# Gathering the experts' tokens from one float32 copy of the residual, with 16 weight slots

## The diff under test

The two fp32r parts become one float32 copy `hn`, written by ScalarE alone; VectorE's eight subtractions (`rest`) are gone. The selection matrices are float32 too, and a feature group is gathered by two float32 matmuls in place of four fp32r ones. The space of the second part becomes two more weight slots: 16 in all, of which nine, not seven, can be filled during the out projection. `yout` is gone: the last norm writes over `h_res`, its squares go to a scratch `sq_y`, one half-row product to `scaled_h`, and the stores read `h_res`.

```diff
-SLOTS = 14
+SLOTS = 16
...
-        WREG_SLOTS = 7
+        WREG_SLOTS = 9
...
-        hn_hi, _, _ = place("hn_hi", [P, NT, KC, P], F32R, HN_HI)
-        hn_lo, _, HN_END = place("hn_lo", [P, NT, KC, P], F32R, HN_LO)
-        yout = place("yout", [P, NT, D], F32, HN_HI)[0]
+        hn = place("hn", [P, NT, KC, P], F32, HN_HI)[0]
...
+        sq_y = place("sq_y", [P, 4, D // 2], F32, MIX)[0]
...
-        sel = small("sel", [P, NT, QUAD, 2, C], F32R)
+        sel = small("sel", [P, NT, QUAD, 2, C])
...
-            for n, freed in ((7, N_OUT - 2), (9, N_OUT - 1), (10, N_OUT)):
+            for freed, n, after in ((N_OUT - 2, WREG_SLOTS, WREG_SLOTS + 2), (N_OUT - 1, WREG_SLOTS + 2, WREG_SLOTS + 3),
+                                    (N_OUT, WREG_SLOTS + 3, SLOTS)):
                 eng.wait_ge(chunk_done, OUT0 + freed)
-                for m in range(n, {7: 9, 9: 10, 10: SLOTS}[n]):
+                for m in range(n, after):
                     load_static(m)
...
-                eng.dma_start(out_rows[:, t, cs], yout[:, t, cs]).then_inc(out_done, 16)
+                eng.dma_start(out_rows[:, t, cs], h_res[:, t, cs]).then_inc(out_done, 16)
...
-                    eng.activation(hn_hi[:, t, :, qs],
+                    eng.activation(hn[:, t, :, qs],
...
-            def rest(b, t):
-                qs = slice(b * BLOCK // KC, (b + 1) * BLOCK // KC)
-                eng.wait_ge(hn_hi_ready, NT * b + t + 1)
-                eng.tensor_tensor(hn_lo[:, t, :, qs],
-                                  h_res[:, t, b * BLOCK:(b + 1) * BLOCK].rearrange("p (q c) -> p c q", c=KC),
-                                  hn_hi[:, t, :, qs].bitcast(F32), ALU.subtract).then_inc(hn_lo_ready, 1)
...
-                eng.scalar_tensor_tensor(out=yout[:, t, cs], in0=h_res[:, t, cs], scalar=stat[:, YRS + t:YRS + t + 1],
+                eng.scalar_tensor_tensor(out=h_res[:, t, cs], in0=h_res[:, t, cs], scalar=stat[:, YRS + t:YRS + t + 1],
...
-            eng.wait_ge(y_sq, 2)
-            eng.tensor_tensor(yout[:, 1, 0:D // 2], h_res[:, 1, 0:D // 2], fgain[:, 0:D // 2], ALU.mult).then_inc(y_mean, 1)
+            eng.tensor_tensor(scaled_h[:, :], h_res[:, 1, 0:D // 2], fgain[:, 0:D // 2], ALU.mult).then_inc(y_mean, 1)
...
-                for part in (hn_hi, hn_lo):
-                    for t in range(NT):
-                        ins = eng.matmul(out.rearrange("p (u s) -> p u s", u=n), part[:, t, kc, :],
-                                         sel_t[:, t, :, 0, :], start=(part is hn_hi and t == 0),
-                                         stop=(part is hn_lo and t == NT - 1))
+                for t in range(NT):
+                    ins = eng.matmul(out.rearrange("p (u s) -> p u s", u=n), hn[:, t, kc, :], sel_t[:, t, :, 0, :],
+                                     start=(t == 0), stop=(t == NT - 1))
```

More of the change, by code:

```diff
@@ L213, in build @@
         HN_HI = STAGE + RING_BYTES * OUT_RING
-        HN_LO = WREG + SLOT_BYTES * WREG_SLOTS
-        hn_hi, _, _ = place("hn_hi", [P, NT, KC, P], F32R, HN_HI)
-        hn_lo, _, HN_END = place("hn_lo", [P, NT, KC, P], F32R, HN_LO)
-        yout = place("yout", [P, NT, D], F32, HN_HI)[0]
-        fgain, _, FGAIN_ROW = place("fgain", [P, D], F32, HN_LO)
+        hn = place("hn", [P, NT, KC, P], F32, HN_HI)[0]
+        fgain, _, FGAIN_ROW = place("fgain", [P, D], F32, HN_HI)
         fgain_row = place("fgain_row", [1, D], F32, FGAIN_ROW)[0]
-        base[0] = max(HN_END, PHASE1_END)
+        scaled_h = place("scaled_h", [P, D // 2], F32, FGAIN_ROW)[0]
+        base[0] = max(WREG + SLOT_BYTES * WREG_SLOTS, PHASE1_END)
         x_t, _, X_END = place("x_t", [P, 4, 4, 4, C], F32, MIX)
@@ L249, in build @@
         g2pc = small("g2pc", [P, KC])
-        sel = small("sel", [P, NT, QUAD, 2, C], F32R)
-        sel_x = small("sel_x", [P, NT, 1, 2, C], F32R)
+        sel = small("sel", [P, NT, QUAD, 2, C])
+        sel_x = small("sel_x", [P, NT, 1, 2, C])
         rt = small("rt", [P, 20, NT, NE])
@@ L314, in build @@
         h_ms, h_rstd, rstd_listed = sem("h_ms"), sem("h_rstd"), sem("rstd_listed")
-        hn_hi_ready, hn_lo_ready = sem("hn_hi_ready"), sem("hn_lo_ready")
+        hn_ready = sem("hn_ready")
         rt_max, rt_exp = sem("rt_max"), sem("rt_exp")
@@ L762, in block_out @@
                 for t in range(NT):
-                    eng.activation(hn_hi[:, t, :, qs],
+                    eng.activation(hn[:, t, :, qs],
                                    h_res[:, t, b * BLOCK:(b + 1) * BLOCK].rearrange("p (q c) -> p c q", c=KC),
-                                   ACT.Copy).then_inc(hn_hi_ready, 1)
+                                   ACT.Copy).then_inc(hn_ready, 1)
             mix_lru(LB - 2)
@@ L852, in _ @@
                 eng.wait_ge(S.added, 4 * B + m + 1)
-                eng.activation(yout[:, t, i * D // 2:(i + 1) * D // 2].rearrange("p (a n) -> p a n", a=2), h_part(t, i),
+                eng.activation(sq_y[:, m, :].rearrange("p (a n) -> p a n", a=2), h_part(t, i),
                                ACT.Square, accum_out=stat[:, YSQ + 2 * t + i:YSQ + 2 * t + i + 1]).then_inc(y_sq, 1)
@@ L856, in _ @@
             eng.wait_ge(y_mean, 3)
-            eng.activation(yout[:, 1, 0:D // 2], yout[:, 1, 0:D // 2], ACT.Copy, scale=stat[:, YRS + 1:YRS + 2])\
+            eng.activation(h_res[:, 1, 0:D // 2], scaled_h[:, :], ACT.Copy, scale=stat[:, YRS + 1:YRS + 2])\
                .then_inc(scaled, 1)
@@ L1110, in _ @@
                     turned_scaled(q // 4)
-                    for t in range(NT):
-                        rest(q // 4, t)
             turned_scaled(BLOCKS - 1)
@@ L1119, in _ @@
                .then_inc(h_ms, 1)
-            rest(BLOCKS - 1, 0)
             eng.wait_ge(h_rstd, 1)
@@ L1180, in _ @@
             eng.tensor_copy(tok_src[:, :, 1:2].rearrange("p t a -> p (t a)"), stat[:, HRS:HRS + NT]).then_inc(rstd_listed, 1)
-            rest(BLOCKS - 1, 1)
             eng.wait_ge(ranks_done, 1)
@@ L1634, in lists @@
                         ins = eng.matmul(ps[:, LIST_BANK, 2 * u:2 * u + 2],
-                                         sel_t[:, t, u, :, :].rearrange("p a s -> p (a s)").bitcast(F32),
+                                         sel_t[:, t, u, :, :].rearrange("p a s -> p (a s)"),
                                          tok_src[:, t, :], start=(t == 0), stop=(t == NT - 1))
@@ L1738, in unit_hidden @@
                 if k == 0:
-                    eng.wait_ge(hn_hi_ready, NT * BLOCKS)
-                    eng.wait_ge(hn_lo_ready, NT * BLOCKS)
+                    eng.wait_ge(hn_ready, NT * BLOCKS)
                     gather(0)
```

## What the kernel has to compute

```
h = h + concat([lru_out, att_out]) @ w_out                # out projection
xt = rmsnorm(h, norm2_g)                                  # (256, 2048)
g_idx = top_k(xt @ rg_w + rg_b, 1)                        # 1 of 4 groups
top_i = top_k(logits of the 4 experts of that group, 2)   # 2 of 4 experts
for e in range(16):                                       # float32 weights
    he = silu(xt @ w_gate[e]) * (xt @ w_up[e])            # 2048 -> 512, twice
    y  = y + gate[:, e] * (he @ w_down[e])                # 512 -> 2048
out = rmsnorm(h + y, final_norm_g)
```

## The kernel as it stood

| | before |
|---|---|
| time, three runs | 893.52, 898.73, 899.00 us; median 898.73 us |
| profiled execution, own time | 899.17 us |
| its span in the profile | 897.6 us |
| mean granted TensorE clock | 0.976 of full speed |
| busy: TensorE, its weight loads, VectorE, ScalarE, GpSimd | 853.3, 563.0, 403.2, 277.5, 46.0 us |
| moved by DMA | 266.42 MB, mean 297 GB/s |
| GB/s in slices 18 to 40 of 40 | 227 196 334 405 422 422 421 420 419 421 421 421 421 422 421 420 422 422 421 420 422 415 115 |
| TensorE in tenths, slices 29 to 40 | 9 9 9 9 9 8 8 9 8 9 9 3 |
| chain that ended last, by engine | PE 78%, DMA 16%, DVE 3% |

### Profiler output for the unedited kernel

How to read it: one execution, slowest core, us unless ns; L and a number is a source line. 1 busy time by engine, 2 the same in 40 slices (tenths; PEclk the granted TensorE clock), 3 DMA queues, 4 the chain that set the end, 5 groups by cost and what they waited for, 6 DMA issues and landing times.

```text
span 897.6 us, 12405 instructions
## 1 busy us (share of the span) xinstructions
PE 853.3 (95%) x5005; PEld 563.0 (63%) x5005; DVE 403.2 (45%) x608; ACT 277.5 (31%) x447; POOL 46.0 (5%) x78
## 2 busy tenths in 40 slices
PE   7999999998999999999999999999999889898993
PEld 6999999998999988888534444334443334233331
DVE  5666666666777855556222223222232222222216
ACT  4444444445678744433201111011110111001103
POOL 4000000000133210000000000000000000000000
PEclk6799999999999999999999999999999999999998
DMA  9355455556665468764899999999999999999992
GB/s 249 86 154 144 140 140 140 140 151 173 174 186 161 140 245 329 269 227 196 334 405 422 422 421 421 419 421 421 421 421 422 421 420 422 422 421 420 422 415 115
DMA packets 127214, 266.42 MB, mean 297 GB/s; under 512 B 9554, under 2 KB 93619, under 8 KB 102323
## 3 DMA queue, kind: packets, MB, share of 16 engines
q1 hardware_dynamic: 126994, 265.76, 78.8%
q10 hardware_dynamic: 178, 0.05, 0.0%
HBM read 263.69 MB, written 2.10 MB: 296 GB/s over the span
## 4 chain that ended last, share of the span: by engine, by line
PE 78%; DMA 16%; DVE 3%; ACT 1%; SPq 1%; ACTq 0%; issue 0%; POOL 0%; DVEq 0%
PE ps L1671 18%; DMA w_slot<-in_exp_w_up 12%; PE ps L1688 9%; PE ps L1393 9%; PE ps L1392 9%; PE ps L1397 9%; PE ps L1564 6%; PE ps L1571 3%; PE ps L1698 3%; DMA w_slot<-in_exp_w_down 3%; PE ps L1644 2%; PE ps L1374 1%; PE ps L1476 1%; PE ps L1386 1%; PE ps L1634 1%; PE ps L1454 1%
## 5 line engine op out<-in xcount | busy, mean ns | idle before, releaser
L1671 PE MATMUL ps<-w_slot,x_t 128*64 128x512 f32 x1024 | 240.1, 600 | 9.8 <-DMA w_slot<-in_exp_w_up 9.8
L1392 PE MATMUL ps<-xt_hi,w_hi 128*128 128x272 f32 (+1 forms) x640 | 166.7, 295 | 0.0
L1393 PE MATMUL ps<-xt_lo,w_hi 128*128 128x272 f32 (+1 forms) x640 | 162.0, 288 | 0.0
L1671 PEld LDWEIGHTS ps<-w_slot,x_t 128*64 128x64 f32 x1024 | 77.2, 136 | 134.9 <-issue 134.5
L886 DVE TENSOR_TENSOR w_lo<-raw,w_hi 128x2048 fp32r<-128x2048 f32 x56 | 127.8, 2286 | 50.8 <-ACT w_hi L630 50.6
L1227 DVE SCALAR_TENSOR_TENSOR h_res<-ps,gates,h_res 128x1024 f32<-128x1024 f32 x64 | 81.7, 1283 | 142.0 <-PE ps L1698 142.0
L630 ACT ACTIVATE w_hi<-raw 128x2048 fp32r<-128x2048 f32 x56 | 107.0, 1913 | 74.0 <-DMA raw<-in_w_out 39.1
L1688 PE MATMUL ps<-w_slot,h_f 128*64 128x512 f32 x504 | 116.5, 611 | 9.0 <-DVE h_f L1236 8.1
L1392 PEld LDWEIGHTS ps<-xt_hi,w_hi 128*128 128x128 f32 x640 | 122.7, 192 | 0.8 <-issue 0.4
L1393 PEld LDWEIGHTS ps<-xt_lo,w_hi 128*128 128x128 f32 x640 | 122.6, 192 | 0.3
L1397 PE MATMUL ps<-xt_hi,w_lo 128*128 128x272 f32 (+1 forms) x640 | 88.8, 286 | 0.0
(11 more groups left out here) (240 smaller groups left out, 788.8 us busy)
## 6 DMA issues: line engine op xcount, KB each, us to landing
w_slot<-in_exp_w_gate SPq DMA_DIRECT2D x64, 1024.0 KB, 22.4
w_slot<-in_exp_w_up SPq DMA_DIRECT2D x64, 1024.0 KB, 23.9
w_slot<-in_exp_w_down SPq DMA_DIRECT2D x64, 1024.0 KB, 24.1
raw<-in_w_in SPq DMA_DIRECT2D x40, 1024.0 KB, 5.7
raw<-in_w_out SPq DMA_DIRECT2D x16, 1024.0 KB, 5.0
h_res<-in_x SPq DMA_DIRECT2D x2, 1024.0 KB, 6.6
out<-yout SPq DMA_DIRECT2D x4, 512.0 KB, 3.8
g_w<-in_gate_a_w SPq DMA_DIRECT2D x8, 64.0 KB, 1.8
```

The lines of the kernel that those rows point to most:

```text
L1392: eng.matmul(o, w_hi[s][:, k, :], act_hi[:, k, t0:], start=(k == 0), stop=False, skip_group_check=True)
L1393: eng.matmul(o, w_hi[s][:, k, :], act_lo[:, k, t0:], start=False, stop=False, skip_group_check=True)
L1671: ins = eng.matmul(ps[side * C:(side + 1) * C, bank, :], x(2 * j + c), w_slot[slots[side]][:, half, c * F:(c + 1) * F], start=(j + c == 0) ...
```

## Measured

New time over old: 1.0036, so close to no change.

| | before | after |
|---|---|---|
| median time | 898.12 us (20 runs, 892.92 to 899.52) | 900.23 us (20 runs, 896.13 to 904.13) |
| ratio | | 1.0036, 95% interval 1.0020 to 1.0053 |
| profiled execution, own time | 899.17 us | 900.07 us |
| its span, mean granted clock | 897.6 us, 0.976 | 898.5 us, 0.982 |
| TensorE busy, VectorE busy | 853.3, 403.2 us | 870.3, 395.8 us |

The change is slower by 0.36%, 3.2 us by the ratio, 2.1 us between the medians. TensorE works 17 us more and the end moves by a fifth of that or less. Weights were what TensorE waited for last; behind the router it now never waits for them.

What follows compares the result with a forecast made beforehand. Weight stream and TensorE run side by side; TensorE becomes the limit to the end. TensorE comes 11 us later, regains 1.7 and about 2.1, so some 7 later: predicted 905 us, 8 in 10 within 897 to 911.

Steps and rivals of the forecast that it cites:

- Two more blocks arrive before the stream is gated: -5.0 us.: Weight stream in the expert part: two more weight blocks, 2.49 us each, arrive early and bring its end forward 5.0 us.
- a float32 record of 256 columns takes 0.227 us: Gather on TensorE: each record takes about 0.227 us against 0.131, so a gather of eight goes from 1.05 to 1.82 us.
- the first quad's gathers put the stream 6.2 us later: First quad: eight gathers add 6.2 us ahead of the first freed slots; the stream by itself would end 1.2 us later.
- TensorE alone comes 11 us later at the down products of unit 13: Expert part, TensorE without waits for weights: reaches unit 13's down products at 827.5 us against 816.6 before, so +11.
- twelve units of 27.7: TensorE's time per unit, from down products of unit 0 and unit 4 lying 110.7 us apart, carried over 12 units.
- the gathers' extra per unit: Units 0 to 11: first gather adds 0.77 us, second sticks out by 0.45; 1.2 us per unit, 14.4 in all.
- what DMA held at the end comes back: From unit 13's down products on: TensorE regains 1.7 us in the slow 8.83 us and about 2.1 us of later waits.
- VectorE's subtractions are not on the chain, and the last norm is moved little: VectorE's subtractions and the last norm: the former are off the chain, the latter moves little; no size given.
- The rival for "not slower": Whole kernel: longer gathers hide waits, clock stays full, stream still ends it with two early blocks kept, 896 us; no separate chance.

## Looking back

### Why the prediction missed the size

The measured slowing is 2.1 us between medians, 3.2 us by the ratio (1.0036, interval 1.0020 to 1.0053); forecast was about 6. Its main cause, shown by the runs: the float32 gathers of the first quad (the first four experts) hold back both TensorE and the weight stream by 6.2 us, those of the later quads add some 13 us to TensorE's work alone, and the two weight blocks that arrive early bring forward the stream alone, by 5.0 us. So TensorE, and no longer the stream, ends the changed kernel, 2.9 us later in the traces, counted from the first gather to the first of the last sums (463.8 us before, 466.7 after). With the 16 slots but a gather as short as before the kernel took 893.1 us (ratio 0.9944); with the float32 gather but 14 slots 905.0 us (1.0080); with both 900.2 us. With both, but the later quads' gathers as short as before, it took 898.5 us (1.0016), and 896.4 us (0.9983) with only the first quad's as short as before.

- "Two more blocks arrive before the stream is gated: -5.0 us." Right, and measured twice: the slots alone shortened the stretch from the first gather to the last sums by 5.1 us, and two kernels that both end on the stream, with 16 and with 14 slots, lay 5.1 us apart.
- That a float32 record of 256 columns takes 0.227 us: right. Sixteen took 3.65 us, 0.228 each, against 2.09 us for sixteen fp32r ones. The Trainium skill, "FP8 and Floating Point Precision", section "TensorE Precision Notes", counts four passes through the array for true FP32. The traces agree: an fp32r matmul of 512 columns takes 0.227 us in the out projection (sixteen in 3.63 us), so four passes of 256 columns, each as fast per column as that one, would be 0.454 us, an estimate; a 256-column float32 matmul, two records, takes 0.456.
- That the first quad's gathers put the stream 6.2 us later, so that with the two early blocks it would end 1.2 us later: right. With the float32 gather in the first quad alone the stretch was 0.9 us longer than before and TensorE waited for weights at its end (898.5 us, ratio 1.0016). The later quads' extra work, some 13 us of TensorE time, added only 2.0 us to that, since TensorE had been waiting for weights in the last quarter.
- That TensorE alone comes 11 us later at the down products of unit 13 (the fourteenth expert): this is the step that failed. Counted from the first gather they came after 405.44 us against 398.75 us, so 6.7 later. Two terms of the sum were too large, both of the stretch between the down products of unit 0 and of unit 12, forecast at 345.6 us (twelve units of 27.7 and eleven times 1.2) and measured at 341.4 us. First, 27.7 us was a mean over four units, one of which holds the 1.9 us of selection lists (30.3 us in the profile after, where the others take 28.2). It was carried over twelve units as if there were three such ones; there are two, as unit 12 gathers nothing for a next quad: 2.5 us, rounding of the mean among it. Second, the gathers' extra per unit came out at 1.05 us and not at 1.2. The first gather rose by 0.78 us as said, but the second moved the down products by 0.35, not 0.45, and these then take 7.07 in place of 7.14 us: 1.6 us over eleven units. These 4.2 us (rounding aside) are the miss: the sum put the end some 7 us later, and it came 2.9 later. The 905 us on record are a little under that sum, 6.3 us above the median before.
- That what DMA held at the end comes back, 1.7 us in the slow down products of unit 13 and about 2.1 us of waits: the size was right, the reason for the 1.7 us was not, and there luck helped. From these down products to the last sums it took 65.1 us before and 61.3 us after, 3.8 us less, and 6.7 - 3.8 = 2.9 us remain, what the traces show. But DMA didn't hold the slow products. With the float32 gather and 14 slots the down products of unit 12 took 8.84 us, and 8.83 us with only the first quad's gather fp32r, with no wait for weights before them in either; the granted clock had fallen (0.91 over 780 to 800 us in both). In the profiled execution of the changed kernel it happened to stay at 1.00. A kernel whose end TensorE sets would keep such 1.7 us; how often the changed kernel's other executions do is not shown.
- That VectorE's subtractions are not on the chain, and the last norm is moved little: right. From the end of the transposes that fill the wait for the router (52 records, 5.90 us in both) to the first gather it is 2.94 us in both, and behind the first of the last sums 16.0 us in both.
- The rival for "not slower" had DMA end the kernel with the gathers hidden, at 896 us. It held for no kernel with a float32 first quad: that quad's gather stands in front of the first freed slot, and with it alone in float32 the kernel took 898.5 us.

The profiled pair differs by only 0.9 us, because the execution profiled after had a start 2.0 us quicker, ahead of anything that the change touches. Read as it stands, the pair would have understated the cost.

### What to carry to other kernels

Where a stream and an engine run side by side, work out two end times, not one, and take the later: work ahead of the first freed buffer delays the stream in full, work behind it costs only what exceeds the engine's slack, and an extra buffer is worth its load time only while the stream is the later one (two slots gave 5.1 us there, and 3.1 us where TensorE ends the kernel that has them). Here the fastest kernel had the slots and gathers as short as before, but its second pair of matmuls only read the rounded copy again: a true second part needs the space of those two slots, so the change traded one for the other. A mean over units of different kinds should be taken apart before it is multiplied; over a dozen units an error of 0.2 us each is as large as the effect.

### What the runs showed of the hardware

The time at which the first gather starts differed by 5.2 us among six profiled kernels whose work up to 340 us is the same, and it went with the granted clock of the first 30 us. Busy time by stretch, of the kernel before, of the changed one and of the changed one with 14 slots (start:end, length, busy time of PE, PEld, DVE, ACT and POOL, granted clock, DMA share, GB/s):

```profile
20.00:30.00 10.00, 10.00 (x42) 8.05 (x41) 6.58 (x11) 3.85 (x9) 0.00 (x0) 0.50 0.29 22
```

```profile
20.00:30.00 10.00, 10.00 (x50) 8.37 (x51) 5.81 (x11) 4.35 (x9) 0.00 (x0) 0.63 0.28 22
```

```profile
20.00:30.00 10.00, 10.00 (x75) 9.00 (x76) 8.18 (x12) 7.29 (x10) 0.00 (x0) 1.00 0.28 22
```

At 0.50, the lower level of 1.2 GHz throughout, the first gather starts at 417.80 us; at 0.63, partly at 2.4 GHz, at 415.80; at 1.00 at 412.62. The other three, at 0.59 to 0.63, lie between, at 416.36 to 416.90 us. TensorE was busy all through this stretch in each, and in the ten microseconds ahead of it 9.80, 9.28 and 9.18 of 10. The Trainium skill, "TensorE: Matmul & The Clock Gate", Part 1, calls the slow start run-variable and less than 1% of a typical span; the slowest and the quickest start here differ by 5.2 us of 898, 0.6%, so the traces agree as far as this difference goes. It is still more than the whole effect of this change.

In the units without a gather TensorE idles 0.86 and 1.38 us around the transposes. The down products behind that pause took 7.14 us in both such units of the changed kernel; in one of the two units of the kernel whose first quad was fp32r they took 8.83 us, with the granted clock at 0.91 over 780 to 800 us. Of the twelve such units in the six profiled executions five took 8.64 to 8.84 us and seven 7.14: the same pause, with a fall of the clock behind it or none.
